# Three mixers of a token tile in one stage: convolution and linear attention laid beside the heads of the sparse attention

## The edit

The two stages become one, `mixers`. The order on TensorE is: column blocks 0 to 2, both compression MLPs, block 5, the compressed keys and values; then the loop over the heads, into which `beside_head(i)` puts column blocks 3 and 4 and the pieces of linear attention and filter. The weights are streamed in that order. VectorE and ScalarE have a `beside_head(i)` of their own at the end of each head step. The number of expert rows in the stage of the first tile goes from 71 to 63, some 3 with every head step in place of 2. Several buffers are folded into others (the transposed probabilities go into the other tile's half of XT).

```diff
         def enter_tail(tt):
-            enter_cols(f"n_in{tt}", a["w_in_2"][0], [0, 512, 1024, 1304, 1816, 2328, 2600])
+            parts = [cols(a["w_in_2"][0], c0, c1) for c0, c1 in ((0, 512), (512, 1024), (1024, 1304), (1304, 1816), (1816, 2328), (2328, 2600))]
+            for i in range(3):
+                enter(f"n_in{tt}{i}", parts[i])
             for s in "kv":
                 enter(f"w1{tt}{s}", a[f"cmp_w1_{s}_2"][0].rearrange("(j p) n -> p j n", p=P))
+            for i in (5, 3, 4):
+                enter(f"n_in{tt}{i}", parts[i])
...
-                        phase(mixers_in, tt, QT, NG, kept, with_pool=by_pool(tt))
-                        phase(nsa_attention, tt, QT, NG, kept)
+                        phase(mixers, tt, QT, NG, kept, with_pool=by_pool(tt))
...
             @block.tensor
...
+                def beside_head(i):
+
+                    if i == 0:
+                        pe.wait_ge(bank_free("ga"), turn("ga"))
+                        b = ready("la")
+                        mul(b[:, 0:GK], GAT[:, :], WAL[:, :], True, True).then_inc(bank_ready("la"), 1)
+                        pe.wait_ge(*landed(f"n_in{tt}3"))
+                        w = slot_of(f"n_in{tt}3")
+                        pe_colpair(PE, w, "conv", XT, [0, 128, 256, 384], t=t)
+                        weight_read(f"n_in{tt}3", "conv")
+                    if i == 1:
+                        pe.wait_ge(*landed(f"n_in{tt}4"))
+                        w = slot_of(f"n_in{tt}4")
+                        pe_colpair(PE, w, "gqk", XT, [0, 128], t=t)
+                        pe_rows(PE, w, "gv", XT, tt, 256, 256)
+                        weight_read(f"n_in{tt}4", "gv")
+                    if i == 2:
+                        pe.wait_ge(*nth("decay_ready", 1))
+                        b = ready("gb")
+                        mul(b[:, 0:P], LA[:, :], con("tri"), True, True).then_inc(bank_ready("gb"), 1)
+                    if i == 4:
+                        pe.wait_ge(*nth("k_decayed", 1))
+                        b = ready("kdt")
+                        tr(b[:, 0:P], KDC[:, :], ident).then_inc(bank_ready("kdt"), 1)
+                        pe.wait_ge(*nth("q_spread", 1))
+                        b = ready("at")
+                        mul(b[:, :], KG[:, :], QBD[:, :, :], True, True).then_inc(bank_ready("at"), 1)
+                    if i == 5:
...
+                            mul(b[:, 0:GV], KDT[r, :], GVS[r, :], True, True).then_inc(bank_ready(f"sd{c}"), 1)
+                    if i == 6:
+                        pe.wait_ge(bank_free("at"), turn("at"))
+                        for c in states:
+                            pe.wait_ge(bank_free(f"sd{c}"), turn(f"sd{c}"))
+                        b = ready("go")
...
+                    if i == 7:
+                        pe.wait_ge(*nth("conv_ready", 1))
+                        b = ready("cvt")
...
+                for i in range(NH + 2):
+                    if i < NH:
...
+                        b = ready(f"s{h}")
+                        mul(b[:, 0:n], q, KS[r, 0, g, 0:n], True, True)
...
+                    beside_head(i)
+                    if 1 <= i <= NH:
+                        h = i - 1
+                        pe.wait_ge(*nth("probs_ready", h + 1))
...
             @block.vector
...
+                def beside_head(i):
...
+                    if i == 1:
+                        conv_steps(0, 6)
+                        V.wait_ge(*nth("decay_ln", 1))
...
+                    if i == 2:
+                        conv_steps(6, 14)
+                    if i == 3:
+                        V.wait_ge(bank_free("gb"), turn("gb"))
+                        V.wait_ge(bank_free("gqk"), turn("gqk"))
+                        V.tensor_tensor(KDC[:, :], KG[:, :], E3[:, :], ALU.mult).then_inc(*tick("k_decayed"))
...
+                        conv_steps(14, 17)
...
+                    if i == 4:
+                        conv_steps(17, 22)
...
+                    if i == 5:
+                        conv_steps(22, 26)
+                        for c in states:
+                            V.wait_ge(bank_ready(f"sd{c}"), turn(f"sd{c}"))
...
+                    if i == 6:
+                        conv_steps(26, CW)
+                        V.wait_ge(*now("conv_ready"))
+                        V.wait_ge(bank_ready("go"), turn("go"))
...
+                    if i == 7:
+                        dve_rsqrt("gla", tt, GST[:, 0, :], GST[:, 1, :])
...
+                    if i == 8:
+                        dve_rsqrt("conv", tt, conv_cells, conv_root)
...
                 for i in range(NH + 2):
-                    gather_some(2)
+                    gather_some(3)
```

More of the change, by code:

```diff
@@ L823, in build @@
         ACTV = sb("ACTV", [P, TT, PICKS], F32, peer_mem)
-        DG = [sb(f"DG{i}", [P, P], F32, peer_mem) for i in range(DIAGS)]
+        DGS = sb("DGS", [P, DIAGS, P], F32, peer_mem)
+        DG = [DGS[:, i, :] for i in range(DIAGS)]
         ROWBUF = [ROWS[:, s, :] for s in range(SLOTS)]
@@ L1716, in tails, with mixers @@
                     phase(final_norm, (tt,), with_pool=by_pool(tt))
-        def mixers_in(block, st, tt, QT, NG, kept):
+        def mixers(block, st, tt, QT, NG, kept):
             KS, VS, CT, CH, STB, QBD, AM, HID, KCMP, VCMP, CWT, POST, BIAS = (kept[k] for k in (
                 "KS", "VS", "CT", "CH", "STB", "QBD", "AM", "HID", "KCMP", "VCMP", "CWT", "POST", "BIAS"))
-            t = slice(tt * P, (tt + 1) * P)
+            t, other = slice(tt * P, (tt + 1) * P), slice((1 - tt) * P, (2 - tt) * P)
             j0, j1 = ((0, N0), (N0, NCMP))[tt]
@@ L1741, in mixers_in @@
             KDT = sb("KDT", [P, GK], F32, st)
-            GVS = sb("GVS", [P, GV], F32, st)
-            GRS = sb("GRS", [P, GV], F32, st)
             GO = sb("GO", [P, GV], F32, st)
-            GSQ = sb("GSQ", [P, GV], F32, st)
             GST = sb("GST", [P, 2, GH], F32, st)
-            conv_cells, conv_root = stat[:, 8 + tt:9 + tt], stat[:, 54 + tt:55 + tt]
+            LX = E1
+            GSQ = SGC[:, :, :].rearrange("p c t -> p (c t)")
+            if tt == 0:
+                GVS, GRS = Y[:, 1, 0:GV], Y[:, 1, GV:2 * GV]
+                MIXO = [Y[:, 1, 512 + 256 * i:512 + 256 * i + 3 * HD].rearrange("p (n d) -> p n d", n=3) for i in range(2)]
+            else:
+                GVS, GRS = (DGS[:, 2 * i:2 * i + 2, :].rearrange("p i t -> p (i t)") for i in range(2))
+                MIXO = [buf[:, :, :].rearrange("p t k -> p (t k)")[:, 0:3 * HD].rearrange("p (n d) -> p n d", n=3) for buf in (GATE, ACTV)]
+            conv_cells, conv_root = stat[:, 8 + tt:9 + tt], stat[:, 54 + tt:55 + tt]
+            n, nc = (tt + 1) * P, (N0, NCMP)[tt]
+            bias_at, seen_at = ((T, 384 + NCMP), (0, 384))[tt]
+            WIDE = 2 * n + 16
+            PR = [sb(f"NP{i}", [P, WIDE], F32, st) for i in range(2)]
+            PTS = [XT[:, 4 * i:4 * i + 2 * (tt + 1), other].rearrange("p (s j) t -> p s j t", s=2) for i in range(2)]
+            PTC = [sb(f"NPC{i}", [nc, P], F32, st) for i in range(2)]
+            MX = sb("NMX", [P, NH, 3], F32, st)
+            SM = sb("NSM", [P, NH, 3], F32, st)
+            FC = sb("NFC", [P, NH, 3], F32, st)
+            groups = [(1, 0, n, "s", 0, bias_at), (0, 2 * n, nc, "s", n, seen_at), (2, n, n, "w", 0, bias_at)]
             @block.tensor
@@ L1784, in _ @@
                 weight_read(f"n_in{tt}2", "vs1")
[L1785 to L1804, removed]
+                for k in range(2):
                     pe.wait_ge(*landed(f"w1{tt}{'kv'[k]}"))
@@ L1814, in hidden @@
                     weight_read(f"w1{tt}{'kv'[k]}", f"hid{k}")
[L1816 to L1849, removed]
+                pe.wait_ge(*landed(f"n_in{tt}5"))
+                w = slot_of(f"n_in{tt}5")
+                pe_colpair(PE, w, "ga", XT, [0], GR, t=t)
+                pe_rows(PE, w, "gr", XT, tt, GR, 256)
+                weight_read(f"n_in{tt}5", "gr")
                 pe.wait_ge(bank_free("hid0"), turn("hid0"))
-                pe.wait_ge(bank_free("hid1"), turn("hid1"))
                 b = ready("kcmp")
@@ L1855, in _ @@
                 last.then_inc(bank_ready("kcmp"), 1)
+                pe.wait_ge(bank_free("hid1"), turn("hid1"))
                 b = ready("vcmp")
@@ L1860, in _ @@
                 last.then_inc(bank_ready("vcmp"), 1)
+                def beside_head(i):
[25 more added lines that the diff above has]
+                    if i == 5:
+                        pe.wait_ge(bank_free("kdt"), turn("kdt"))
+                        pe.wait_ge(bank_free("gv"), turn("gv"))
+                        for c in states:
+                            r = slice(GCH * (c % 2), GCH * (c % 2) + GCH)
+                            b = ready(f"sd{c}")
+                            mul(b[:, 0:GV], KDT[r, :], GVS[r, :], True, True).then_inc(bank_ready(f"sd{c}"), 1)
[4 more added lines that the diff above has]
+                        b = ready("go")
+                        for h in range(GH):
```

(164 more changed lines are left out.)

256 lines of the change are left out of this document (102 added, 154 removed).

## The computation

```python
h = rms_norm_2(x, mix_norm_g[i])
z = h @ w_in[i]
(nq, kc, vc, ks_, vs_, kw, vw, ng, cu, gq, gk, gv, ga, gr) = jnp.split(z, split_at, axis=-1)
kc = compress_kv(heads(kc, 2), ...)   # blocks of 32 tokens -> 2048x256 MLP -> one key
vc = compress_kv(heads(vc, 2), ...)
y_nsa = nsa_attention(heads(nq, 8), kc, vc, ..., jax.nn.sigmoid(ng), rel_bias)   # 8 heads, 3 softmaxes each
y_conv = conformer_conv(cu, ...)      # GLU, 31 taps per channel, layer norm, silu
log_a = jax.nn.log_sigmoid((ga @ gla_w_alpha[i] + gla_b_alpha[i])) / GLA_TAU
o = gla_chunked(gq, gk, gv, log_a)    # 4 heads, chunks of 64 tokens, a state between chunks
y_gla = rms_norm_2(o, gla_norm_g[i]) * jax.nn.silu(gr)
x = x + jnp.concatenate([y_nsa, y_conv, y_gla], axis=-1) @ w_out[i]
```

## Baseline

| | |
|---|---|
| time, median of 3 runs | 2413.77 us (2410.83 to 2414.64) |
| profiled execution | 2415.85 us, span 2413.8 us |
| mean granted TensorE clock | 0.766 of full speed |
| TensorE matmul busy | 1610.8 us (67%) |
| VectorE busy | 1454.0 us (60%) |
| ScalarE busy | 321.3 us (13%) |
| GpSimd busy | 980.2 us (41%) |
| DMA moved | 753.26 MB, mean 312 GB/s |

### Its profile

How to read it: one execution, slowest core, us unless ns; L and a number is a source line. 1 busy time by engine, 2 the same in 40 slices (tenths; PEclk the granted TensorE clock), 3 DMA queues, 4 the chain that set the end, 5 groups by cost and what they waited for, 6 DMA issues and landing times. The chain is left out here.

```text
span 2413.8 us, 16941 instructions
## 1 busy us (share of the span) xinstructions
PE 1610.8 (67%) x5186; PEld 951.3 (39%) x5186; DVE 1454.0 (60%) x3166; ACT 321.3 (13%) x771; POOL 980.2 (41%) x1042
## 2 busy tenths in 40 slices
PE   8989400067655629876473896756767667898997
PEld 6556400032224415522341552246533233486453
DVE  1132698868777883688688367877887658243001
ACT  1121000011111110111120111111320001122001
POOL 0000076656664645566555456743455433000000
PEclk9869755589976559897666899767568878775898
DMA  7304499999999999999999999999899999660671
GB/s 244 121 1 154 116 376 371 372 333 361 374 360 405 399 404 338 376 361 351 407 398 397 328 367 375 370 402 389 299 332 401 397 398 380 224 228 34 210 264 66
DMA packets 264370, 753.26 MB, mean 312 GB/s; under 512 B 21246, under 2 KB 46541, under 8 KB 263642
## 3 DMA queue, kind: packets, MB, share of 16 engines
q0 software_dynamic: 147456, 536.94, 58.5%
q1 hardware_dynamic: 116826, 215.25, 25.2%
HBM read 749.50 MB, written 2.62 MB: 312 GB/s over the span
## 5 line engine op out<-in xcount | busy, mean ns | idle before, releaser
L868 POOL DMA_INDIRECT ROWS<-in_peer_u,IDX x512 | 484.4, 946 | 510.4 <-DVE ROWS L913 263.8
L868 POOL DMA_INDIRECT ROWS<-in_peer_v,IDX x512 | 486.3, 950 | 391.9 <-DVE XP L917 132.6
L913 DVE SCALAR_TENSOR_TENSOR ROWS<-ROWS,XP 128x1024 f32<-128x1024 f32 x512 | 598.3, 1216 | 24.7 <-issue 20.9
L917 DVE SCALAR_TENSOR_TENSOR XP<-ROWS,GATE,XP 128x1024 f32<-128x1024 f32 x316 | 406.1, 1285 | 98.2 <-DMA ROWS<-in_peer_v,IDX 84.1
L276 PE MATMUL bank<-ring,XT 128*128 128x512 f32 (+6 forms) x960 | 407.0, 585 | 63.2 <-DMA ring<-in_ffn_w_up 23.6
L276 PE MATMUL bank<-ROWS,DG 128*128 128x512 f32 x774 | 377.2, 643 | 104.7 <-DMA ROWS<-in_peer_v,IDX 72.8
L276 PEld LDWEIGHTS bank<-ring,XT 128*128 128x128 f32 x960 | 193.2, 209 | 265.7 <-issue 197.2
L276 PEld LDWEIGHTS bank<-ROWS,DG 128*128 128x128 f32 x774 | 154.9, 206 | 320.1 <-issue 202.9
L276 PE MATMUL bank<-XT,ring 128*128 128x128 f32 (+2 forms) x1248 | 204.3, 324 | 38.0 <-issue 21.3
L276 PEld LDWEIGHTS bank<-XT,ring 128*128 128x128 f32 (+1 forms) x1248 | 186.2, 203 | 58.3 <-issue 31.4
L276 PE MATMUL bank<-KEYT,QP 128*128 128x128 f32 x128 | 22.6, 342 | 225.8 <-DVEq L438 225.8
(11 more groups left out here) (358 smaller groups left out, 1641.7 us busy)
## 6 DMA issues: line engine op xcount, KB each, us to landing
ring<-in_peer_w_q SPq DMA_DIRECT2D x12, 2048.0 KB
ring<-in_ple_w_gate SPq DMA_DIRECT2D x11, 2048.0 KB
ring<-in_ffn_w_up SPq DMA_DIRECT2D x8, 2048.0 KB
ring<-in_ffn_w_gate SPq DMA_DIRECT2D x7, 2048.0 KB
ring<-in_a_w_in SPq DMA_DIRECT2D x6, 2048.0 KB
ring<-in_w_in SPq DMA_DIRECT2D x6, 2048.0 KB
ring<-in_ffn_w_down SPq DMA_DIRECT2D x6, 2048.0 KB
ROWS<-in_peer_u,IDX POOLq DMA_INDIRECT x512
```

Source lines behind the costliest of these rows:

```text
L868: G.indirect_dma_start(ROWBUF[slot(n, c)][:, :], None, tables[table], bass.IndirectOffsetOnAxis(IDX[:, tt, c:c + 1], axis=0)).then_inc(row ...
L913: V.scalar_tensor_tensor(row, row, 1.0, XP[:, :], ALU.mult, ALU.mult, accum_out=ACTV[:, tt, c:c + 1]).then_inc(row_used, 1)
L917: V.scalar_tensor_tensor(XP[:, :], row, gate, XP[:, :], ALU.mult, ALU.add).then_inc(row_used, 1)
```

## Timing with the edit

Change in run time: +1.5%.

The kernel with the merged stage took 2446.61 us (median of 7 runs, 2438.01 to 2448.71), the kernel before 2409.15 us (median of 8 runs that include the first three). The ratio of the means is 1.0146, with a 95% interval of 1.0126 to 1.0165: about 35 us slower. The profiled execution took 2439.84 us, its span is 2437.8 us.

A forecast was written before the change was run, and what follows sets the result against it. It took TensorE's path to bound the second tile and transfers to bound the first tile's surroundings: 2413.8 - 9 (second tile) - 6 (first tile) = about 2399 us, range 2384 to 2413.

The forecast's parts named there:

- The step that failed: the first tile: First tile around the stage boundary: transfers bound it, DMA share about 0.80; filling all is worth 13 us, counted as 6.
- The rows taken out of the stage: First tile's stage: eight fewer expert rows taken and the last two weight blocks later, reasons for counting 6 us, not 13.
- The second tile's idle time: Second tile's projection stage: 7.9 us of TensorE idle time, where it takes turns with VectorE, would be filled.
- the 3 us for waits: Second tile, from the fourth head on: TensorE waits in order for VectorE's products, an estimated 3 us given back.
- The value MLP at the better clock: Second tile's opening: value MLP at the key MLP's better clock, 9.9 against 13.8 us, 4.0 us back.
- The other side that was named: Both tiles' heads: in-order waits and six shared banks add 3 us in seven steps, near 2441 us; slower given 0.08.

## Looking back

### Why the prediction was wrong

Forecast were 2399 us and a gain of 15 us, 9 in the second tile and 6 in the first; the change made the kernel about 35 us slower (ratio 1.0146, 1.0126 to 1.0165).

**The main cause.** The merged stage projects the filter's column block only in the first head step. So once its rows of the opening are done, VectorE has nothing of its own to do while TensorE runs the two compression MLPs, and its in-order program stands at the first head's scores: 42.8 us in the first tile, 35.7 in the second. The filter's 17 us, the linear attention and three expert rows a step then lie in the head steps of the first tile, which took 11.1 us each instead of 4.0. The shorter opening of that stage gave back 36.9 us; the steps and what follows them cost 57.5. That the place of the filter is the main cause is shown by moving it alone, its projection with it: with block 3 and all 31 taps ahead of the heads the kernel took 2415.38 us, a ratio of 1.0018, and with the expert rows of before as well 1.0002.

**The step that failed: the first tile.** The prediction read a DMA share of 0.80 around the stage boundary, beside one of 1.04 ahead of it, as room that a steadier use of rows would fill, and counted a gain of 6 us. The transfers were not the limit there. Gathers are issued as VectorE gives back row slots (before the change GpSimd waited for it for 90.9 us of this stage), and VectorE was already full in the heads: 33.00 us of 35 in the last line of the prediction's own rows for this tile, and 25.9 of the 27.7 us of the seven steps. More VectorE work laid beside these heads could only lengthen them. Over the stage VectorE was busy for 130.5 of 166.3 us, so its waits, 36 us and 33.5 of them ahead of the heads' scores, were the room to fill. After the change its work is 123.2 us and its waits 63.7 us. The stage grew by 20.6 us and the DMA share fell to 0.59 in its last 52 us. With the stages merged in the second tile only, the ratio was 0.9998, so all of the loss comes from the first tile's change.

**The rows taken out of the stage.** The prediction said eight fewer rows are taken there and charged them loosely within the 6 us. By the program they are six: 71 before, as stated, but 65 after and not 63 (the traces show 73 and 67 between the two transposes, which take in two of a neighbouring piece). The stage behind worked off 23 rows of this kind where it had been 16, and grew by 8.3 us, since its gates need all of them. That term was missing from the sum. With the six rows put back ahead of the first head, and nothing else changed, the stage behind was back at 40.6 us and the ratio was 1.0094 (1.0060 to 1.0128); but the stage itself grew by 3.4 us more, so their place matters too.

**The second tile's idle time.** The prediction took 7.9 us of TensorE's idle time in the projections as filled, less 3 us for in-order waits in the heads. It was filled: TensorE's idle time ahead of the heads fell from 7.9 to 0.9 us. But in the heads it rose from 2.3 to 11.0 us, because from the second head on TensorE waited for what VectorE had postponed (the largest wait, 3.2 us, is for the decays of the linear attention). So the 3 us for waits was mis-sized: they measured nearly 9 us and cost all of the gain. The overlap exists, though. With the filter ahead, in the second tile alone, the stage shrank from 131.0 to 123.0 us, of which 5.5 are idle time of TensorE and 2.6 its busy time, and the kernel ran at 0.9962 of before. That is close to the 9 us of the prediction, for a kernel with the filter elsewhere.

**The value MLP at the better clock.** The prediction counted 4.0 us because the key MLP had taken 9.9 us and the value MLP 13.8. Back to back in the dense opening they took 23.40 us together, against 23.70 before. The granted clock was 1.00 ahead of them, 0.87 in their first 5.8 us and 0.50 in the rest. The 4 us were never there, in any of the variants (23.3 to 23.9 us).

**The other side that was named.** The strongest way to a slower kernel was given as in-order waits and six shared accumulator banks that make head steps as long as VectorE's and TensorE's work together, near 2441 us. That it came close in time is luck. It was made of 3 us more a step in both tiles, 42 us, less the 15 us of gain. Measured, the first tile's steps grew by 7 us, in the main through VectorE's own work; in the second tile the longer heads were paid for by the shorter opening. The six accumulator banks are not what did it, as they stay shared in the kernel with the filter moved ahead of the heads, at 1.0018.

What stays open: in the merged variant with the filter ahead and the rows of before, the first tile is still 10.4 us longer than before (176.7 for 166.3). Its VectorE work is the same (130.65 against 130.47 us), so these are waits, 46 against 36 us. Its opening is 17.3 us shorter than before, but the seven steps are 22.2 us longer and what follows the last head's scores 5.4. Which order would remove the waits was not tried.

### What to carry to other kernels

When work is moved beside a loop, list for the engine that sets the pace what it can run in every long stretch of the others, and look for the first wait in its program order that ends that list. A low DMA share tells nothing of spare time if the issue of transfers hangs on that engine's progress; look first whether that engine is full in the stretch, and if it is, put nothing more there. Work with one early input and one late consumer, such as a filter on VectorE, belongs beside the longest stretch of another engine, and its input must be produced ahead of that stretch.

### What the runs showed of the hardware

TensorE's clock fell in a stretch without any gap. These are stretches of the changed kernel in the second tile, in the columns of the table of stretches above: projections with 128 to 152 columns, then the MLPs' matmuls (128x128 weights against 16 columns), and, after the dots, projections and scores of 128 and 256 columns beside the first two heads:

```profile
2130.00:2142.20 12.20, 12.20 (x110) 12.20 (x109) 2.90 (x8) 4.55 (x14) 0.00 (x0) 1.00 0.73 238
2142.20:2148.00 5.80, 5.80 (x49) 5.80 (x47) 0.00 (x0) 1.64 (x3) 0.00 (x0) 0.87 1.03 383
2148.00:2154.00 6.00, 6.00 (x30) 6.00 (x29) 0.00 (x0) 0.44 (x2) 0.00 (x0) 0.50 0.70 222
2154.00:2160.00 6.00, 6.00 (x30) 6.00 (x29) 0.00 (x0) 0.00 (x0) 0.00 (x0) 0.50 0.87 326
...
2174.40:2192.00 17.60, 17.57 (x128) 16.12 (x129) 2.99 (x17) 7.20 (x17) 0.00 (x0) 1.00 0.69 239
```

From 2142 to 2160 us TensorE is busy all the time and the granted clock goes from 1.00 to 0.50, that is from 2.4 to 1.2 GHz; it is back at 1.00 from 2174.4 us on, beside the first heads. The Trainium skill, "TensorE: Matmul & The Clock Gate", section "What's actually happening", says that the gate is set by how busy the array has been recently. If the profile's busy column is meant, a gapless stream should have kept the clock, and this trace does not agree. No run here shows what the gate counts instead.

TensorE's stream of matmuls stuttered in the first tile's key MLP. With 20 more rows ahead of the heads its matmuls came singly, with 0.5 to 2.6 us between them that the profile puts down to "issue", that is, to nothing it shows, 16.3 us in all:

```profile
1657.45 0.18 PE L280 MATMUL bank<-FLT,ring 128*128 128x14 f32 x1 [2.56 <-issue]
1660.25 0.18 PE L280 MATMUL bank<-FLT,ring 128*128 128x14 f32 x1 [2.61 <-issue]
```

The kernel with six more rows there shows the same, 4.4 us in all. The DMA share was 1.04 in both, but full DMA engines alone do not do it: in the changed kernel the same 64 matmuls ran in 13.84 us without a gap, at the same share of 1.04.

```profile
1638.81:1652.60 13.79, 13.79 (x64) 13.72 (x64) 1.62 (x4) 0.00 (x0) 3.52 (x4) 0.50 1.04 394
```

What TensorE lacked in these gaps was not measured.
